# Opening of an eight-core trunk layer: x squared and turned in two halves, eight PSUM banks, VectorE alone taking them out

## The chip, the cores and the metric

The kernel runs as one program on all eight cores of one Trainium2 chip. Nothing passes between the cores: each core computes 32 of the 256 output tokens and reads all weights for itself. The metric is the device time of the slowest core, in microseconds. The median of three timed runs of the kernel before is 496.49 us (496.06 to 496.94).

## The reference, cut to what matters

One pre-norm residual layer with three parallel branches (latent attention, causal pooling, gated linear attention), all float32, 256 tokens of width 2048:

```
h = rmsnorm(x, norm_g)
proj = h @ w_in                       # one wide projection feeds all branches and gates
y_a = mla_branch(...) * silu(z_a)     # latent attention
y_b = pool_branch(u_b, ...) * silu(z_b)   # trailing-window mean minus the token
y_c = gla_branch(...) * silu(z_c)     # gated linear attention
p = einsum('bsnw,nwd->bsnd', stack(y_a, y_b, y_c), w_branch)
merged = sum(sigmoid(gates + b_merge) * p)
out = rmsnorm(x + merged @ w_out, final_norm)
```

The change touches only what comes before the projection: the norm of x, its transposition to hT (channels on partitions, with the gain multiplied in), and the pool mix, which is the pooling window applied to the normed tokens.

## The kernel before, in words

**The stream.** SyncE's queue (SP) loads x in two blocks of 128 tokens (1024 KB each, L326) and then all weights in one fixed order (STREAM, L335) into a ring in SBUF. The first 16 tiles ("a") hold 128 rows of w_in each, 2592 KB; the ring has room for four of them. Tile s may be issued only when TensorE has counted slot_used far enough (ROOM_AFTER), that is, for the fifth "a" tile, when the first has been used.

**The opening.** Each engine has its own list of instructions, written out by hand, with semaphores between them; an engine works strictly down its list.

- ScalarE issues seven small loads (constants, gains, rows, positions and others), then squares both x blocks with a running sum (L675, L677). The square's elementwise output is scratch, put into h_all.
- GpSimd (POOL) waits for both sums and forms 1/sqrt(mean + eps) for both blocks at once (inv_root, L939 and L941), then waits for the positions and computes the rotary angles.
- VectorE makes two diagonal matrices from the two columns of roots (L767), the scaled pooling band (L768) and the scaled causal mask (L770).
- TensorE waits for both x blocks and both diagonals, then multiplies 128x128 blocks of x by the diagonal, which transposes and scales them (L379). Eight groups of four such blocks (two channel tiles, both token blocks) go to three PSUM banks in turn; from the fourth group on each waits until the bank's last content is out.
- Even groups are taken out by ScalarE (L684), odd ones by VectorE (L776), one instruction of 128x256 for each channel tile, with the gain as a per-partition scalar. VectorE then copies the core's own 32 tokens out of hT (h_own, L779).
- TensorE multiplies the 16 blocks of x's second half by the band (L388, the pool mix) into banks 3 to 6; VectorE takes them out with the gain (gained, L788) into poolT.
- TensorE waits for h_own, for the row constants, for all four parts of poolT and for two constants, and then issues the openers: three matmuls of one row by zeros that start the accumulation in banks 2, 3 and 6 (L404).

**The projection of the "a" tiles.** For each of 16 tiles TensorE runs the groups L411 to L423: latent keys and rope keys for all tokens, then the own-token projections from h_own and poolT, and last the keys of the linear attention (L423), which counts slot_used. After each of the first five tiles a small matmul spreads row constants over the partitions (spread_rows, L395) and ScalarE copies them out. After the 16 tiles come the other tiles in the order of the stream; the change touches none of that.

Of the kernel before, what the change touches and what calls it, by code (L numbers as in the profile page):

```python
# [35 lines left out]
CHUNK = 64  # L36
EPS = 1e-6
# [9 lines left out]
KT = D // P  # L47
# [127 lines left out]
def trunk_kernel(nc, x, positions, consts, mask, rows, spread, gains, gate_w, small_w, w_in, mla_w_uq, mla_w_ukT, mla_w_uv,  # L175
# [13 lines left out]
    with ExitStack() as ctx:  # L189
# [3 lines left out]
        def sem(name):  # L193
            return ctx.enter_context(nc.semaphore(name))
# [59 lines left out]
        token_sum = sb("token_sum", [P, P])  # L254
# [22 lines left out]
        token_sum_done, pool_const, ones_set = (sem("token_sum_done"), sem("pool_const"), sem("ones_set"))  # L277
        rows_spread, rows_copied, x_ssq, x_ms = (sem("rows_spread"), sem("rows_copied"), sem("x_ssq"), sem("x_ms"))
        x_rstd, diag_done, band_done, causal_done = (sem("x_rstd"), sem("diag_done"), sem("band_done"), sem("causal_done"))
        xT_ready, hT_even, hT_odd, own_copied = (sem("xT_ready"), sem("hT_even"), sem("hT_odd"), sem("own_copied"))  # L280
# [35 lines left out]
        GLA_BANKS = (1, 2, 0, 3)  # L316
        BRANCH_BANK = (7, 6, 1)
        VC_BANK, YC_BANK, OUT_BANK = 4, 5, 5

        block = ctx.enter_context(nc.Block())  # L320

# [20 lines left out]
        def _(pe):  # L342
# [25 lines left out]
                return h_own[:, kt, :]  # L368


            pe.wait_ge(x_landed[0], 16)
            pe.wait_ge(x_landed[1], 16)
            pe.wait_ge(diag_done, TB)
            for a in range(KT // 2):
                if a >= 3:
                    pe.wait_ge((hT_even, hT_odd)[(a - 3) % 2], 2 * ((a - 3) // 2 + 1))
                for n in range(2):
                    for tb in range(TB):
                        last = mm(bank[a % 3][:, (2 * n + tb) * P:(2 * n + tb + 1) * P], x_tok[:, tb, (2 * a + n) * P:(2 * a + n + 1) * P],  # L379
                                  rstd_diag[:, tb, :], start=True, stop=True)  # L380
                last.then_inc(xT_ready, 1)


            pe.wait_ge(band_done, 1)
            for q in range(4):
                for n in range(4):
                    kt = 4 * q + n
                    last = mm(bank[3 + q][:, n * P:(n + 1) * P], x_tok[:, 1, kt * P:(kt + 1) * P], band_norm, start=True, stop=True)  # L388
                last.then_inc(pool_mixed, 1)

            def spread_rows(n):

                if n:
                    pe.wait_ge(rows_copied, n)
                mm(bank[ROW_BANK], spread_in, row_in[:, n * NCOL:(n + 1) * NCOL], start=True, stop=True).then_inc(rows_spread, 1)  # L395


            pe.wait_ge(own_copied, 1)
            pe.wait_ge(rows_landed, 32)
            pe.wait_ge(poolT_done, 4)  # L400
            pe.wait_ge(ones_set, 1)
            pe.wait_ge(zero_set, 1)
            for b in (OWN_BANK, *K_BANKS):
                mm(bank[b], ones[0:1, 0:P], zero_row, start=True, stop=False)  # L404
            for kt in range(KT):
                first, end = kt == 0, kt == KT - 1
                w = slot("a", kt)[:, 0]
                w_z = w[:, A_ZA:A_Q].rearrange("p (s n) -> p s n", s=3)
                for tb in range(TB):
                    tokens = hT[:, kt, tb * P:(tb + 1) * P]  # L410
                    mm(bank[tb], tokens, w[:, LORA:2 * LORA], start=first, stop=end)  # L411
                    mm(bank[OWN_BANK][:, KR_AT[tb]:KR_AT[tb] + ROPE], tokens, w[:, A_KROPE:A_ZA], start=False, stop=False)  # L412
                for j in range(G4):
                    mm(bank[OWN_BANK][group(j), 0:P], h_own[:, kt, :], w[:, j * P:(j + 1) * P], start=False, stop=False)  # L414
                for j in range(G4):
                    mm(bank[4][group(j), :].rearrange("p (s n) -> p s n", s=2), h_own[:, kt, :], w_z[:, 0:3:2, j * 256:(j + 1) * 256],  # L416
                       start=first, stop=end)
# [244 lines left out]
        def _(act):  # L662
# [9 lines left out]


            act.wait_ge(x_landed[0], 16)
            fn(h_all[:, 0:D], x_tok[:, 0, :], ACT.Square, accum_out=ssq_x[:, 0:1]).then_inc(x_ssq, 1)  # L675
            act.wait_ge(x_landed[1], 16)
            fn(h_all[:, D:2 * D], x_tok[:, 1, :], ACT.Square, accum_out=ssq_x[:, 1:2]).then_inc(x_ssq, 1)  # L677
            act.wait_ge(x_ssq, 2)
            act.wait_ge(gains_landed, 16)
            for a in range(0, KT // 2, 2):  # L680
                act.wait_ge(xT_ready, a + 1)
                for n in range(2):
                    kt = 2 * a + n
                    fn(hT[:, kt, :], bank[a % 3][:, n * SEQ:(n + 1) * SEQ], ACT.Copy, scale=g_norm[:, kt:kt + 1]).then_inc(hT_even, 1)  # L684
            for n in range(R_END // NCOL):
                act.wait_ge(rows_spread, n + 1)
                fn(row_all[:, n * NCOL:(n + 1) * NCOL], bank[7], ACT.Copy).then_inc(rows_copied, 1)
# [71 lines left out]
        def _(dve):  # L759
# [5 lines left out]
            dve.wait_ge(x_rstd, 1)  # L765
            for tb in range(TB):
                v.tensor_scalar(rstd_diag[:, tb, :], ident, rstd_x[:, tb:tb + 1], None, ALU.mult).then_inc(diag_done, 1)  # L767
            v.tensor_scalar(band_norm, bandT, rstd_x[:, 1:2], None, ALU.mult).then_inc(band_done, 1)  # L768
            for tb in range(TB):
                v.tensor_scalar(causal_norm[:, tb, :], causal[:, tb, :], rstd_x[:, tb:tb + 1], None, ALU.mult).then_inc(causal_done, 1)  # L770
            dve.wait_ge(gains_landed, 16)
            for a in range(1, KT // 2, 2):
                dve.wait_ge(xT_ready, a + 1)
                for n in range(2):
                    kt = 2 * a + n
                    v.tensor_scalar(hT[:, kt, :], bank[a % 3][:, n * SEQ:(n + 1) * SEQ], g_norm[:, kt:kt + 1], None, ALU.mult).then_inc(hT_odd, 1)  # L776
            dve.wait_ge(hT_even, KT // 2)
            dve.wait_ge(hT_odd, KT // 2)
            v.tensor_copy(h_own, hT[:, :, SEQ - OWN:SEQ]).then_inc(own_copied, 1)  # L779

            v.tensor_reduce(same_token, ident.rearrange("p (j t) -> p t j", j=G4), AX_X, ALU.add).then_inc(same_done, 1)
# [3 lines left out]
            def gained(dst, src, gains_):  # L785

                n = gains_.shape[1]
                return v.tensor_tensor(dst, src.rearrange("p (k t) -> p k t", k=n), gains_.unsqueeze(2).broadcast_to(list(dst.shape)), ALU.mult)  # L788

            for q in range(4):  # L790
                dve.wait_ge(pool_mixed, q + 1)
                gained(poolT[:, 4 * q:4 * q + 4, :], bank[3 + q], g_norm[:, 4 * q:4 * q + 4]).then_inc(poolT_done, 1)

            def rotate(src, cos, sin, dst, done, n):

# [134 lines left out]
        def _(pool):  # L930
# [1 line left out]
            g.memset(minus_half, -0.5).then_inc(pool_const, 1)  # L932
            pool.wait_ge(pool_const, 1)

            def inv_root(dst, ssq, of, ready, at, mid, at_mid, done):

                n = ssq.shape[1]
                pool.wait_ge(ready, at)
                g.tensor_scalar(ms_tmp[:, 0:n], ssq, 1.0 / of, EPS, ALU.mult, ALU.add).then_inc(mid, 1)  # L939
                pool.wait_ge(mid, at_mid)  # L940
                g.tensor_tensor(dst, ms_tmp[:, 0:n], minus_half[:, 0:n], ALU.pow).then_inc(done, 1)  # L941

            inv_root(rstd_x, ssq_x, D, x_ssq, 2, x_ms, 1, x_rstd)


            count = [0]
# [124 lines left out]
```

## Time and profile before

| what | before |
|---|---|
| median of the timed runs | 496.49 us (496.06 to 496.94) |
| profiled execution, its own time | 500.78 us |
| span of its slowest core (core 6) | 498.6 us; all cores 494.0 to 498.6 |
| PE busy | 326.2 us, 65% of the span |
| PEld, DVE, ACT, POOL busy | 149.2, 39.4, 38.4, 30.8 us |
| DMA packets of SP's queue | 162.27 MB, 96.9% of 16 engines' span |
| mean rate of the core | 327 GB/s |
| chain that ended last | DMA 49%, PE 32%, issue 18% |

PE is TensorE's matmuls and PEld its weight loads, DVE is VectorE, ACT ScalarE, POOL GpSimd, SP SyncE. The span runs from the first to the last instruction of a core; the execution's own time lies a little above the longest span. All times in the views count from the span's start. An engine's busy time says how long it worked, not that the kernel waited for it; the chain of waits follows the end back, step by step, to what released it. PEclk is the share of TensorE's full clock of 2.4 GHz that was granted, so 0.50 is its lower level of 1.2 GHz.

### The profile page before, as it was taken

The page shows a single profiled execution, that of the slowest core. Times are in us where ns is not written, and L with a number is a line of the kernel's source. Part 1 is how long each engine was busy: PE and PEld are TensorE (multiplying, and loading weights), DVE is VectorE, ACT ScalarE, POOL GpSimd, SP SyncE. Part 2 cuts the span into 40 slices and gives each one's busy share as a digit, 9 for nine tenths or more (in the row PEclk, how much of TensorE's full clock was granted, in tenths as well). Part 3 has the DMA queues.
Part 4 walks back from the last instruction along what each step waited for, and adds up shares of the span by engine and source line. Part 5 has one row for each costly group of instructions (what it writes and reads, how often), then busy time and mean ns, then how long its engine had stood idle before and what let it go on. Part 6 is the DMA issues. An engine that isn't in the chain of part 4 may idle for free.

```text
span 498.1 us, 4907 instructions; the slowest of 8 cores (494.0 to 498.6 us)
## 1 busy us (share of the span) xinstructions
PE 326.2 (65%) x2256; PEld 149.2 (30%) x2256; DVE 39.4 (8%) x87; ACT 38.4 (8%) x71; POOL 30.8 (6%) x79
## 2 busy tenths in 40 slices
PE   0699999988795552725858254655679745556545
PEld 0665556644452210202323221111136411111001
DVE  0230000000003000000001000000611101010000
ACT  2300020000002000000020000000620000000000
POOL 0078400000001000000000000000000000000000
PEclk9989999989798795966879666567666856567786
DMA  8999999999999999999999999999999999999992
GB/s 231 322 337 327 328 334 330 343 336 345 324 343 337 330 347 342 329 338 346 341 328 353 331 344 339 335 343 330 330 345 318 329 335 345 338 329 346 341 313 110
DMA packets 13479, 162.99 MB, mean 327 GB/s; under 512 B 1529, under 2 KB 2942, under 8 KB 6542
## 3 DMA queue, kind: packets, MB, share of 16 engines
q1 hardware_dynamic: 12832, 162.27, 96.9%
q10 hardware_dynamic: 626, 0.40, 0.3%
q8 instruction: 17, 0.28, 0.2%
q14 instruction: 4, 0.03, 0.0%
HBM read 162.41 MB, written 0.26 MB: 327 GB/s over the span
## 4 chain that ended last, share of the span: by engine, by line
DMA 49%; PE 32%; issue 18%; ACT 1%; POOL 0%; SPq 0%; POOLq 0%; DVE 0%; DVEq 0%; ACTq 0%
DMA ring<-w_in_dram 38%; PE bank L411 6%; PE bank L423 5%; DMA ring<-mla_w_uv_dram 5%; PE bank L448 4%; DMA ring<-w_branch_dram 4%; PE bank L416 2%; DMA x_tok<-x_dram 2%; PE bank L379 2%; PE bank L359 2%; PE bank L421 1%; PE bank L395 1%; PE bank L414 1%; PE bank L412 1%; PE bank L607 1%
## 5 line engine op out<-in xcount | busy, mean ns | idle before, releaser
L448 PE MATMUL bank<-ring,h_own 128*32 128x512 f32 x384 | 71.3, 813 | 0.0
L442 PE MATMUL bank<-h_all,ring 128*16 128x256 f32 x32 | 14.1, 536 | 76.5 <-DMA ring<-w_in_dram 76.5
L411 PE MATMUL bank<-ring,h_all 128*128 128x512 f32 x64 | 38.9, 692 | 7.5 <-DMA ring<-w_in_dram 7.5
L642 PE MATMUL bank<-ring,h_all 128*32 128x512 f32 x112 | 20.8, 886 | 18.5 <-DMA ring<-w_out_dram 18.0
L423 PE MATMUL bank<-h_all,ring 128*128 128x256 f32 x128 | 31.9, 392 | 0.0
L448 PEld LDWEIGHTS bank<-ring,h_own 128*32 128x32 f32 x384 | 20.9, 147 | 35.2 <-issue 34.4
L442 PEld LDWEIGHTS bank<-h_all,ring 128*16 128x16 f32 x32 | 2.0, 102 | 86.5 <-DMA ring<-w_in_dram 81.1
L423 PEld LDWEIGHTS bank<-h_all,ring 128*128 128x128 f32 x128 | 23.0, 189 | 9.1 <-issue 6.6
L444 PE MATMUL bank<-ring,h_own 128*32 128x256 f32 x128 | 25.6, 551 | 0.0
L359 PE MATMUL bank<-ring,ycT 128*32 128x512 f32 x64 | 13.5, 988 | 12.1 <-DMA ring<-w_branch_dram 12.1
L379 PE MATMUL bank<-rstd_diag,x_tok 128*128 128x128 f32 x64 | 9.3, 319 | 16.5 <-DVE rstd_diag L767 16.5
L412 PEld LDWEIGHTS bank<-ring,h_all 128*128 128x128 f32 x64 | 13.4, 209 | 17.8 <-issue 17.8
L359 PE MATMUL bank<-ring,ybT 128*32 128x512 f32 x64 | 13.0, 952 | 6.9 <-DMA ring<-w_branch_dram 6.9
L416 PE MATMUL bank<-ring,h_own 128*32 128x512 f32 x128 | 17.4, 614 | 0.0
L359 PE MATMUL bank<-ring,h_all 128*32 128x256 f32 x128 | 11.5, 511 | 7.1 <-DMA ring<-w_in_dram 6.3
L359 PE MATMUL bank<-ring,yaT 128*32 128x512 f32 x64 | 11.9, 882 | 6.0 <-DMA ring<-w_branch_dram 6.0
L411 PEld LDWEIGHTS bank<-ring,h_all 128*128 128x128 f32 x64 | 11.3, 211 | 14.0 <-DMA ring<-w_in_dram 9.1
L379 PEld LDWEIGHTS bank<-rstd_diag,x_tok 128*128 128x128 f32 x64 | 9.1, 234 | 16.5 <-issue 16.5
L642 PEld LDWEIGHTS bank<-ring,h_all 128*32 128x32 f32 x112 | 3.8, 142 | 34.2 <-DMA ring<-w_out_dram 25.8
L955 POOL TENSOR_SCALAR scan_mem<-scan_mem 128x96 f32<-128x96 f32 x29 | 13.1, 452 | 2.5
L1011 POOL TENSOR_TENSOR zc<-zc,row_all 128x256 f32<-128x256 f32 x1 | 0.7, 727 | 187.8 <-ACT zc L727 187.8
L412 PE MATMUL bank<-ring,h_all 128*128 128x64 f32 x64 | 11.5, 264 | 0.0
(192 smaller groups left out, 258.6 us busy)
## 6 DMA issues: line engine op xcount, KB each, us to landing
ring<-w_in_dram SPq DMA_DIRECT2D x16, 3592.0 KB, 26.2
ring<-w_in_dram SPq DMA_DIRECT2D x16, 2592.0 KB, 20.7
ring<-w_branch_dram SPq DMA_DIRECT2D x12, 2048.0 KB, 25.7
ring<-w_out_dram SPq DMA_DIRECT2D x7, 2048.0 KB, 28.0
ring<-w_in_dram SPq DMA_DIRECT2D x8, 1024.0 KB, 23.7
ring<-mla_w_uq_dram SPq DMA_DIRECT2D x4, 768.0 KB, 22.7
x_tok<-x_dram SPq DMA_DIRECT2D x2, 1024.0 KB, 10.2
ring<-mla_w_ukT_dram SPq DMA_DIRECT2D x1, 2048.0 KB, 29.1
```

The costliest lines, as they stand in the source:

```text
L359: last = mm(dst[group(j), 0:width], stationary(kt, j), w[:, t, j * width:(j + 1) * width], start=kt == 0 and not opened, stop=kt == n * kt ...
L379: last = mm(bank[a % 3][:, (2 * n + tb) * P:(2 * n + tb + 1) * P], x_tok[:, tb, (2 * a + n) * P:(2 * a + n + 1) * P], rstd_diag[:, tb, :], ...
L395: mm(bank[ROW_BANK], spread_in, row_in[:, n * NCOL:(n + 1) * NCOL], start=True, stop=True).then_inc(rows_spread, 1)
L411: mm(bank[tb], tokens, w[:, LORA:2 * LORA], start=first, stop=end)
L412: mm(bank[OWN_BANK][:, KR_AT[tb]:KR_AT[tb] + ROPE], tokens, w[:, A_KROPE:A_ZA], start=False, stop=False)
L416: mm(bank[4][group(j), :].rearrange("p (s n) -> p s n", s=2), h_own[:, kt, :], w_z[:, 0:3:2, j * 256:(j + 1) * 256], start=first, stop=end)
L423: last = mm(bank[K_BANKS[h // 2]][:, h % 2 * SEQ:(h % 2 + 1) * SEQ], w[:, A_K + h * G_DK:A_K + (h + 1) * G_DK], hT[:, kt, :], start=False, ...
L442: mm(bank[LR_BANK][0:G_RANK, 0:SEQ], w[:, 0:G_RANK], hT[:, kt, :], start=first, stop=end)
L444: mm(bank[ZC_BANK][group(j), 0:256], h_own[:, kt, :], w[:, G_ZC + j * 256:G_ZC + (j + 1) * 256], start=first, stop=end)
L448: last = mm(bank[GATE_BANKS[n]][group(j), :], h_own[:, kt, :], w[:, at:at + NCOL], start=first, stop=end)
L642: last = mm(bank[OUT_BANK][group(j), :], mT[:, kt % 4, group(kt // 4)], w[:, t, j * NCOL:(j + 1) * NCOL], start=False, stop=False)
L955: step(g.tensor_scalar(o, i0, s0, None, op0))
```

## The change

ScalarE's two squares write their scratch to mixT, and the second waits for the first. POOL forms the two roots one after the other, each as soon as its own sum is there. VectorE makes the first diagonal before the second root exists. TensorE turns x block by block: the 16 channel tiles of block 0 into banks 0, 1, 4, 5, those of block 1 into banks 2, 3, 6, 7, four tiles to a bank, with no wait for a bank. VectorE alone takes all eight banks out, one instruction of 128x512 each, with the gains broadcast. The pool mix goes into block 0's four banks and waits for each to be taken out. The openers wait for hT_done 8 in place of h_own, the row constants and poolT; the wait for half of poolT stands before the first tile, the waits for h_own and the rest of poolT inside it, and the wait for the row constants before the first spread_rows. VectorE's two small constants (same_token, token_sum) move behind poolT. ScalarE takes none of these banks out any more.

```diff
+        TURN_BANKS = ((0, 1, 4, 5), (2, 3, 6, 7))
...
-            pe.wait_ge(x_landed[0], 16)
-            pe.wait_ge(x_landed[1], 16)
-            pe.wait_ge(diag_done, TB)
-            for a in range(KT // 2):
-                if a >= 3:
-                    pe.wait_ge((hT_even, hT_odd)[(a - 3) % 2], 2 * ((a - 3) // 2 + 1))
-                for n in range(2):
-                    for tb in range(TB):
-                        last = mm(bank[a % 3][:, (2 * n + tb) * P:(2 * n + tb + 1) * P], x_tok[:, tb, (2 * a + n) * P:(2 * a + n + 1) * P],
-                                  rstd_diag[:, tb, :], start=True, stop=True)
-                last.then_inc(xT_ready, 1)
+            for tb in range(TB):
+                pe.wait_ge(x_landed[tb], 16)
+                pe.wait_ge(diag_done, tb + 1)
+                for q in range(4):
+                    for n in range(4):
+                        kt = 4 * q + n
+                        last = mm(bank[TURN_BANKS[tb][q]][:, n * P:(n + 1) * P], x_tok[:, tb, kt * P:(kt + 1) * P], rstd_diag[:, tb, :], start=True, stop=True)
+                    last.then_inc(xT_ready, 1)
...
             pe.wait_ge(band_done, 1)
             for q in range(4):
+                pe.wait_ge(hT_done, q + 1)
                 for n in range(4):
                     kt = 4 * q + n
-                    last = mm(bank[3 + q][:, n * P:(n + 1) * P], x_tok[:, 1, kt * P:(kt + 1) * P], band_norm, start=True, stop=True)
+                    last = mm(bank[TURN_BANKS[0][q]][:, n * P:(n + 1) * P], x_tok[:, 1, kt * P:(kt + 1) * P], band_norm, start=True, stop=True)
...
                 if n:
                     pe.wait_ge(rows_copied, n)
+                else:
+                    pe.wait_ge(rows_landed, 32)
...
-            pe.wait_ge(own_copied, 1)
-            pe.wait_ge(rows_landed, 32)
-            pe.wait_ge(poolT_done, 4)
+            pe.wait_ge(hT_done, 8)
...
+            pe.wait_ge(poolT_done, 2)
             for kt in range(KT):
...
+                if first:
+                    pe.wait_ge(own_copied, 1)
+                    pe.wait_ge(poolT_done, 4)
...
             act.wait_ge(x_landed[1], 16)
-            fn(h_all[:, D:2 * D], x_tok[:, 1, :], ACT.Square, accum_out=ssq_x[:, 1:2]).then_inc(x_ssq, 1)
-            act.wait_ge(x_ssq, 2)
-            act.wait_ge(gains_landed, 16)
-            for a in range(0, KT // 2, 2):
-                act.wait_ge(xT_ready, a + 1)
-                for n in range(2):
-                    kt = 2 * a + n
-                    fn(hT[:, kt, :], bank[a % 3][:, n * SEQ:(n + 1) * SEQ], ACT.Copy, scale=g_norm[:, kt:kt + 1]).then_inc(hT_even, 1)
+            act.wait_ge(x_ssq, 1)
+            fn(mixT, x_tok[:, 1, :], ACT.Square, accum_out=ssq_x[:, 1:2]).then_inc(x_ssq, 1)
...
+            def turned(tb, q):
+
+                dve.wait_ge(xT_ready, 4 * tb + q + 1)
+                gained(hT[:, 4 * q:4 * q + 4, tb * P:(tb + 1) * P], bank[TURN_BANKS[tb][q]], g_norm[:, 4 * q:4 * q + 4]).then_inc(hT_done, 1)
+
+            diagonal(0)
+            dve.wait_ge(gains_landed, 16)
+            turned(0, 0)
+            turned(0, 1)
+            diagonal(1)
             v.tensor_scalar(band_norm, bandT, rstd_x[:, 1:2], None, ALU.mult).then_inc(band_done, 1)
+            turned(0, 2)
+            turned(0, 3)
             for tb in range(TB):
                 v.tensor_scalar(causal_norm[:, tb, :], causal[:, tb, :], rstd_x[:, tb:tb + 1], None, ALU.mult).then_inc(causal_done, 1)
...
+            for q in range(4):
+                turned(1, q)
+            dve.wait_ge(hT_done, 8)
             v.tensor_copy(h_own, hT[:, :, SEQ - OWN:SEQ]).then_inc(own_copied, 1)
...
-            inv_root(rstd_x, ssq_x, D, x_ssq, 2, x_ms, 1, x_rstd)
+            for tb in range(TB):
+                inv_root(rstd_x[:, tb:tb + 1], ssq_x[:, tb:tb + 1], D, x_ssq, tb + 1, x_ms, tb + 1, x_rstd, tb)
```

## Rows read from the trace of the kernel before

**Rows 1.** The page's slices: the span in 40 equal parts, busy tenths and GB/s.
```profile
DMA  8999999999999999999999999999999999999992
GB/s 231 322 337 327 328 334 330 343 336 345 324 343 337 330 347 342 329 338 346 341 328 353 331 344 339 335 343 330 330 345 318 329 335 345 338 329 346 341 313 110
```

**Rows 2.** The list of cores: span and mean granted TensorE clock.
```profile
core 5: 498.1 us, clock 0.784
core 6: 498.6 us, clock 0.807
```

**Rows 3.** The chain of waits of core 6: start us, us, what.
```profile
16.85 10.13 PE bank L379 x64
26.98 3.57 PE bank L388 x32
...
31.57 4.20 PE bank L404 x6
35.76 2.00 PE bank L411 x2
...
41.88 1.92 PE bank L423 x8
...
79.53 0.86 PE bank L411 x2
...
85.42 0.86 PE bank L411 x2
...
103.14 24.82 DMA ring<-w_in_dram
```

**Rows 4.** DMA issues of core 6: count, KB each, median us from issue to landing.
```profile
ring<-w_in_dram SPq DMA_DIRECT2D x16, 2592.0 KB, 20.3
...
gain<-gains_dram ACTq DMA_DIRECT2D x1, 14.0 KB, 13.1
```

**Rows 5.** Stretches of core 6: busy us of each engine, PEclk, DMA share, GB/s.
```profile
10.00:36.00 26.00, 18.14 (x103) 15.18 (x104) 7.80 (x20) 6.66 (x12) 8.41 (x22) 0.94 0.99 321
34.00:36.00 2.00, 2.00 (x4) 0.50 (x3) 0.00 (x0) 0.00 (x0) 1.66 (x5) 0.50 1.01 342
42.00:50.00 8.00, 8.00 (x55) 4.62 (x55) 0.00 (x0) 0.60 (x1) 6.65 (x17) 1.00 0.85 278
44.00:46.00 2.00, 2.00 (x7) 0.76 (x7) 0.00 (x0) 0.60 (x1) 1.66 (x5) 1.00 0.71 160
50.00:100.00 50.00, 50.00 (x373) 28.73 (x375) 0.00 (x0) 4.04 (x6) 6.42 (x17) 1.00 1.00 329
105.00:145.00 40.00, 32.54 (x244) 18.54 (x243) 0.00 (x0) 0.00 (x0) 0.00 (x0) 0.96 1.00 338
```

**Rows 6.** Waits of SP, core 6, first 60 us: total us, times, longest us.
```profile
SPq L335 <- PE bank L423: 52.8, 3, 39.2
```

**Rows 7.** The same waits of SP on core 5.
```profile
SPq L335 <- PE bank L423: 50.0, 3, 36.4
```

**Rows 8.** A stretch of core 5, same columns as rows 5.
```profile
42.00:50.00 8.00, 8.00 (x52) 4.26 (x53) 0.00 (x0) 1.19 (x2) 6.65 (x17) 1.00 1.00 325
```

**Rows 9.** Timeline of core 6: start us, us, engine, line, instruction.
```profile
9.30 1.91 ACT L675 ACTIVATE h_all<-x_tok 128x2048 f32<-128x2048 f32 x1 [3.79 <-DMA x_tok<-x_dram]
...
15.39 0.72 POOL L941 TENSOR_TENSOR stat<-stat 128x2 f32<-128x2 f32 x1
16.22 0.48 DVE L767 TENSOR_SCALAR rstd_diag<-const,stat 128x128 f32<-128x128 f32 x2 [14.57 <-POOL stat L941]
```

**Rows 10.** Groups by line and shape, core 6, first 36 us: busy us, mean ns.
```profile
L776 DVE TENSOR_SCALAR h_all<-bank,gain 128x256 f32<-128x256 f32 x8 | 3.5, 479 | 7.2 <-PE bank L379 7.2
...
L788 DVE TENSOR_TENSOR mixT<-bank,gain 128x512 f32<-128x512 f32 x4 | 2.5, 680 | 0.0
```

**Rows 11.** Stretches of core 7, same columns as rows 5.
```profile
42.00:50.00 8.00, 8.00 (x54) 4.24 (x54) 0.00 (x0) 0.60 (x1) 6.59 (x16) 1.00 0.99 374
...
105.00:145.00 40.00, 30.94 (x243) 17.95 (x242) 0.00 (x0) 0.00 (x0) 0.00 (x0) 1.00 1.00 338
```

More of the change, by code:

```diff
@@ L279, in trunk_kernel @@
         x_rstd, diag_done, band_done, causal_done = (sem("x_rstd"), sem("diag_done"), sem("band_done"), sem("causal_done"))
-        xT_ready, hT_even, hT_odd, own_copied = (sem("xT_ready"), sem("hT_even"), sem("hT_odd"), sem("own_copied"))
+        xT_ready, hT_done, own_copied = (sem("xT_ready"), sem("hT_done"), sem("own_copied"))
         pool_mixed, poolT_done, za_done, zb_silu = (sem("pool_mixed"), sem("poolT_done"), sem("za_done"), sem("zb_silu"))
@@ L674, in _ @@
             act.wait_ge(x_landed[0], 16)
-            fn(h_all[:, 0:D], x_tok[:, 0, :], ACT.Square, accum_out=ssq_x[:, 0:1]).then_inc(x_ssq, 1)
+            fn(mixT, x_tok[:, 0, :], ACT.Square, accum_out=ssq_x[:, 0:1]).then_inc(x_ssq, 1)
             act.wait_ge(x_landed[1], 16)
-            fn(h_all[:, D:2 * D], x_tok[:, 1, :], ACT.Square, accum_out=ssq_x[:, 1:2]).then_inc(x_ssq, 1)
-            act.wait_ge(x_ssq, 2)
-            act.wait_ge(gains_landed, 16)
-            for a in range(0, KT // 2, 2):
-                act.wait_ge(xT_ready, a + 1)
-                for n in range(2):
-                    kt = 2 * a + n
-                    fn(hT[:, kt, :], bank[a % 3][:, n * SEQ:(n + 1) * SEQ], ACT.Copy, scale=g_norm[:, kt:kt + 1]).then_inc(hT_even, 1)
+            act.wait_ge(x_ssq, 1)
+            fn(mixT, x_tok[:, 1, :], ACT.Square, accum_out=ssq_x[:, 1:2]).then_inc(x_ssq, 1)
             for n in range(R_END // NCOL):
@@ L764, in _, with gained, diagonal @@
             dve.wait_ge(const_landed, 16)
-            dve.wait_ge(x_rstd, 1)
-            for tb in range(TB):
-                v.tensor_scalar(rstd_diag[:, tb, :], ident, rstd_x[:, tb:tb + 1], None, ALU.mult).then_inc(diag_done, 1)
+            def gained(dst, src, gains_):
+                n = gains_.shape[1]
+                return v.tensor_tensor(dst, src.rearrange("p (k t) -> p k t", k=n), gains_.unsqueeze(2).broadcast_to(list(dst.shape)), ALU.mult)
+            def diagonal(tb):
+                dve.wait_ge(x_rstd, tb + 1)
+                v.tensor_scalar(rstd_diag[:, tb, :], ident, rstd_x[:, tb:tb + 1], None, ALU.mult).then_inc(diag_done, 1)
+            def turned(tb, q):
[6 more added lines that the diff above has]
+            diagonal(1)
             v.tensor_scalar(band_norm, bandT, rstd_x[:, 1:2], None, ALU.mult).then_inc(band_done, 1)
+            turned(0, 2)
+            turned(0, 3)
             for tb in range(TB):
                 v.tensor_scalar(causal_norm[:, tb, :], causal[:, tb, :], rstd_x[:, tb:tb + 1], None, ALU.mult).then_inc(causal_done, 1)
[L771 to L778, printed above, removed]
+            for q in range(4):
+                turned(1, q)
+            dve.wait_ge(hT_done, 8)
             v.tensor_copy(h_own, hT[:, :, SEQ - OWN:SEQ]).then_inc(own_copied, 1)
+            for q in range(4):
+                dve.wait_ge(pool_mixed, q + 1)
+                gained(poolT[:, 4 * q:4 * q + 4, :], bank[TURN_BANKS[0][q]], g_norm[:, 4 * q:4 * q + 4]).then_inc(poolT_done, 1)
             v.tensor_reduce(same_token, ident.rearrange("p (j t) -> p t j", j=G4), AX_X, ALU.add).then_inc(same_done, 1)
@@ L783, in _ @@
             v.tensor_copy(token_sum.rearrange("p (j t) -> p j t", j=G4), same_token.unsqueeze(1).broadcast_to([P, G4, OWN])).then_inc(token_sum_done, 1)
[L785 to L792, printed above, removed]
             def rotate(src, cos, sin, dst, done, n):
@@ L933, in _, with inv_root @@
             pool.wait_ge(pool_const, 1)
-            def inv_root(dst, ssq, of, ready, at, mid, at_mid, done):
+            def inv_root(dst, ssq, of, ready, at, mid, at_mid, done, first=0):
                 n = ssq.shape[1]
+                ms = ms_tmp[:, first:first + n]
                 pool.wait_ge(ready, at)
-                g.tensor_scalar(ms_tmp[:, 0:n], ssq, 1.0 / of, EPS, ALU.mult, ALU.add).then_inc(mid, 1)
+                g.tensor_scalar(ms, ssq, 1.0 / of, EPS, ALU.mult, ALU.add).then_inc(mid, 1)
                 pool.wait_ge(mid, at_mid)
-                g.tensor_tensor(dst, ms_tmp[:, 0:n], minus_half[:, 0:n], ALU.pow).then_inc(done, 1)
-            inv_root(rstd_x, ssq_x, D, x_ssq, 2, x_ms, 1, x_rstd)
+                g.tensor_tensor(dst, ms, minus_half[:, 0:n], ALU.pow).then_inc(done, 1)
+            for tb in range(TB):
+                inv_root(rstd_x[:, tb:tb + 1], ssq_x[:, tb:tb + 1], D, x_ssq, tb + 1, x_ms, tb + 1, x_rstd, tb)
             count = [0]
```

## The prediction

> **What bounds the kernel now.** I read the page's slices first: the row DMA stands at 9 in 38 of the 40 slices, at 8 in the first and 2 in the last, and GB/s lies near 335 between the first slice and the last two [rows 1]. The kernel streams 163 MB of weights once, so I took the transfers as the bound and every engine as a follower, and asked the other views one thing: does anything in the opening stop the stream? The list of cores gives the end: core 6 is last with 498.6 us, core 5 next with 498.1 [rows 2]. The profiled execution took 500.78 us, 2.2 us around that span; the median of the timed runs is 496.49, so 4.3 us (0.9%) less; differences found in the trace are carried over as they are.
>
> The chain of waits shows the opening as one line of TensorE work: the turns of x at 16.85, the pool mix at 26.98, the openers at 31.57, the first tile of the stream at 35.76; that tile's last group ends at 43.81 (41.88 + 1.92) [rows 3]. From 103.14 on the chain is transfers: TensorE has caught up. What counts of the opening is when tile 0 is given back. The ring holds four 2592 KB tiles [rows 4]; the fifth may be issued only when tile 0 is used. Two x blocks (128 x 2048 x 4 bytes, 1024 KB each) and four tiles are 12.7 MB. The first three slices of 12.5 us move (231 + 322 + 337) x 12.46 = 11.1 MB by 37.4 us, and the other 1.6 MB at 327 GB/s last to about 42 us, 43 with the small constants [rows 1]. SP's longest wait is 39.2 us on core 6 and 36.4 us on core 5 [rows 6, 7], so core 6 got its room 2.8 us later, just too late: its rate falls to 160 GB/s in 44 to 46 us, and over 42 to 50 us it is 278 against 338 when it streams undisturbed (105 to 145 us) [rows 5]. The loss is (338 - 278) x 8 / 338 = 1.4 us. Core 5 has 325 in the same 8 us, by the same sum 0.3 us [rows 8]. The change can win back about this and nothing else of the opening.
>
> **The change, part by part.**
> *First half early.* Today the turns wait for both halves; afterwards block 0 is squared (from 9.30 us, 1.91 and a short read of the sum, so to 11.3), rooted on POOL (a small instruction and one of 0.72, both again for block 1) and made into one diagonal (half of 0.48), ready at about 12.8 us [rows 9]. The new wait of block 1's square for block 0's (one scratch for both) is met before block 1 has landed; behind POOL's added pair stands only the angle chain, which waits for a late transfer anyway. It has 32 matmul records; the pool mix has as many of the same shape in 3.57 us without a stall [rows 3], so block 0 is turned from 12.9 to 16.5. Block 1's square and root end as before, so its diagonal stands near 16.5 (before, the two began at 16.22). So TensorE goes on with block 1 to about 20.2 and, if hT_done allows, with the pool mix to about 23.8.
>
> *Eviction by VectorE alone.* Away go 8 ScalarE and 8 VectorE instructions (479 ns each on VectorE); in come 8 of the form that already takes out the pool mix, 128x512 in 680 ns [rows 10], so 5.4 us. The first cannot start before the gains, which land 13.1 us after an issue in the second microsecond [rows 4], at some 14.3 us. Behind that wait stand block 1's diagonal and the band matrix, and TensorE behind them; but two evictions end at 15.7, before the root of block 1. Then diagonal and band (0.5 together), two evictions (to about 18.2), the small causal pair and four more: 21.3, or 0.7 after the last turn, whichever is later; with h_own 21.8. The bank waits that held TensorE before (10.13 us for 64 records against 2 x 3.57) are gone, since eight banks need none. ScalarE loses its share and has nothing else to do before the rows.
>
> *Openers before poolT.* The pool mix's new waits (hT_done 1 to 4), with the openers and the whole stream queued behind them, are met by 18.2. Its evictions run one behind it and end near 24.7. The openers now want only hT_done 8, so they start at about 24 instead of 31.57; poolT_done 2 is met before they end, poolT_done 4 and own_copied long before the middle of tile 0. The wait for the row constants moves behind tile 0 and is met there. If the openers and tile 0 cost what they did (31.57 to 43.81 = 12.2 us, part of it at a granted clock of 0.50, the 1.2 GHz level [rows 5]), tile 0 is back at 36.3, 7.5 us sooner. Bounds: at 0.50 throughout, the two 128x512 pairs take 2.00 us against 0.86 [rows 3], and tile and openers at most 17 us: 41; at full clock about 9: 33. Either is ahead of the 43 us at which the stream runs out.
>
> *What 7.5 us of TensorE are worth.* Nothing later in the stream: while TensorE lags (50 to 100 us) core 6 streams 329 GB/s, and when it waits for tiles (105 to 145) 338, both at a DMA share of 1.00 [rows 5]. I cost the difference at nothing, since no idle transfer engine stands behind it; if it were the lag after all, it would be 2.7% of the some 30 us by which the lag is shorter, 0.8 us. So the price of the stall is the sum: core 6 gains between 0 and 1.4 us. But core 5, which had no such stall, is only 0.5 us behind; the slowest core improves by 0.5.
>
> There is a second reason for less than 1.4. Over the 8 us in which core 6 has 278, core 7 has 374, against 338 in 105 to 145 us [rows 5, 11], which is (374 - 338) x 8 / 338 = 0.85 us won by the neighbour. Two thirds of the loss were not lost to the pair, and core 7 will give them back. The Trainium skill, HBM Reference, section Specifications (TRN2), says why: the two cores of a domain share its bandwidth, and one alone goes well above its share. The trace agrees (374 beside 278, 338 beside 338). By that rule the pair as a whole gets back only (1.42 - 0.85) / 2 = 0.3 us a core, and the sum would read 496.2.
>
> Sum: 498.6 becomes 498.1, the profiled time 500.3, the median 496.0.
>
> **The rivals.**
> *A, the forecast:* a stall of one core goes, the next core sets the end: 496.0, own range 495.5 to 496.9.
> *B, the whole stall comes back in time:* if in the timed runs the core that ends last is the one that stalled, or several cores stall, 1.4 us come back: 495.1. For it: core 6 is last, and its stall is 1.4 us. Against: core 5 shows 0.3 at most and ends only 0.5 us before it [rows 2, 8].
> *C, slower, a full queue streams worse:* with TensorE ahead sooner, three or four tiles are queued from 36 us on. With four queued at the start (10 to 36 us) core 6 had 321 GB/s, 5% under 338 [rows 5]. If depth were the cause, the 56 us from 44 to 100 would lose 2.8 us: 499.3. It decides once the queue is never below three tiles. Against: at 105 to 145 us TensorE waits for every tile, so the queue is as full, and the rate is 338; the early stretch also carries the small constants.
> *D, slower, TensorE's clock:* TensorE reaches the stream sooner. A tile takes 5.89 us at full clock (79.53 to 85.42) against 2592 KB / 338 = 7.85 us of transfer, so the lag closes by 2 us a tile, and 7.5 us are four tiles: it waits from about 72 instead of 103.14 [rows 3]. If those waits drop it to 0.50, a tile takes 11.8 us, 3.9 more than its transfer; after some six tiles in a row the three tiles in hand are used up, and each further one costs 3.9: 500.4. Against: at 105 to 145 us, with just these waits, the granted clock is 0.96, and the share of DMA stays 1.00 [rows 5]. [...]
> *E, it does not do what it says:* VectorE's 14 instructions hold TensorE, and tile 0 comes back near 43 as before: 496.5.
>
> **How the numbers follow.** Two medians of this kernel can be told apart from about 0.2%, 1.0 us; 495.5 to 497.5 is no change. Chances: A 0.60, E 0.06, B 0.23, C 0.05, D 0.03, and 0.03 that the order of the cores on the shared memory falls out worse by over 1 us. Faster is B, 0.23; same is A and E, 0.66; slower 0.11. The range reaches B's whole price and a little for the 0.8 us that I set at nothing, 494.8, and upward a microsecond, 497.4; C and D lie outside.
>
> **What would show it.** Right: the first group of matmuls on block 0 near 12.8; openers near 24; tile 0's last group ending near 36; SP's longest wait down from 39.2 to about 32 us; no core under 300 GB/s in 42 to 50 us; the first wait of TensorE for a tile near 72; rates at 50 to 145 us as before. Wrong: a rate from 50 us on that differs from before by over 1% on all cores (C or the 0.8 us), a clock near 0.50 from 72 to 140 us with tiles late (D), openers after 29 us (E), or a time under 495.5 with rates unchanged from 50 us on (B).

## The result and the profile after

The changed kernel takes 493.89 us (median of 13 runs, 492.98 to 496.26); the kernel before takes 495.74 (13 runs, 494.23 to 498.79; the three from before the forecast are among them, and the ten others have a median of 495.4). The ratio is 0.9963, 95% interval 0.9948 to 0.9979: faster by 0.37%, some 1.8 us. In two later sets, each with its own runs of the kernel before, the same file gave 0.9954 (0.9938 to 0.9970) and 0.9973 (0.9954 to 0.9993). The forecast was "no change", 496.0 us, with a range of 494.8 to 497.4; the measured time lies below it.

The opening did what the prediction said. These pieces of the chain of waits of core 6 answer to [rows 3] (start us, us, what):

```profile
13.15 9.63 PE bank L378 x64
22.78 3.57 PE bank L387 x32
26.35 2.77 PE bank L403 x6
29.12 1.06 PE bank L411 x2
...
33.29 1.93 PE bank L426 x8
...
56.67 21.64 DMA ring<-w_in_dram
78.36 1.13 PE bank L411 x2
```

The turns begin at 13.15 instead of 16.85, the openers at 26.35 instead of 31.57, and tile 0 is given back at 33.29 + 1.93 = 35.2 instead of 43.8 us. The first transfer in the chain ends TensorE's wait at 78.36.

What the stream made of it, on the same core (the columns of [rows 5]):

```profile
42.00:50.00 8.00, 8.00 (x54) 4.16 (x52) 0.00 (x0) 0.60 (x1) 6.65 (x17) 1.00 0.96 332
44.00:46.00 2.00, 2.00 (x20) 1.22 (x22) 0.00 (x0) 0.04 (x1) 1.66 (x5) 1.00 1.09 375
50.00:100.00 50.00, 45.59 (x342) 25.62 (x340) 0.00 (x0) 3.44 (x5) 5.59 (x15) 1.00 1.01 345
105.00:145.00 40.00, 31.84 (x255) 18.43 (x248) 0.00 (x0) 0.00 (x0) 0.00 (x0) 1.00 0.99 343
```

The hole at 44 to 46 us (160 GB/s in [rows 5]) is gone, and 50 to 100 us, which was 2.7% under 105 to 145, is level with it. The page's slices answer to [rows 1]; the core is 4, now the slowest. (The slices of [rows 1], and the busy times, packets and chain shares in the table of the time before, are those of core 5, span 498.1 us, and not of core 6.)

```profile
DMA  8999999999999999999999999999999999999992
GB/s 238 318 341 332 351 332 337 344 343 337 342 348 339 334 360 348 337 345 341 352 346 334 354 334 336 336 351 336 340 343 326 329 347 340 340 346 332 344 323 95
```

And the list of cores (span, mean granted clock), for [rows 2]:

```profile
core 4: 492.1 us, clock 0.780
core 5: 491.6 us, clock 0.771
...
core 7: 488.9 us, clock 0.809
```

SP's waits (line, total us, times, longest us) on core 6 and then on core 4, where TensorE had a part of 30 to 42 us at the 1.2 GHz level (granted clock 0.79 over the stretch), answer to [rows 6, 7]:

```profile
SPq L336 <- PE bank L426: 50.9, 4, 30.5
...
SPq L336 <- PE bank L426: 54.1, 4, 33.7
```

SP's longest wait is the ruler for all that follows. It begins at about 4.6 us (43.8 - 39.2 in [rows 3, 6]) and ends when tile 0 is given back and the fifth tile issued. In the changed kernel it lies between 29.0 and 33.7 us on the eight cores, in the kernel before between 35.3 and 39.2.

### The profile page after: what moved, and what is told of

Its sections match the earlier page's. It is cut to its first block, busy times and chain, and to the rows that moved or that the text cites. A ratio compares the mean times of both kernels' runs of the same rounds, so it can differ in the third digit from the quotient of the medians.

```text
span 492.1 us, 4903 instructions; the slowest of 8 cores (488.9 to 492.1 us)
## 1 busy us (share of the span) xinstructions
PE 330.2 (67%) x2256; PEld 148.0 (30%) x2256; DVE 41.4 (8%) x87; ACT 35.0 (7%) x63; POOL 31.3 (6%) x81
## 4 chain that ended last, share of the span: by engine, by line
DMA 50%; PE 30%; issue 18%; ACT 1%; POOL 0%; POOLq 0%; SPq 0%; DVE 0%; DVEq 0%; ACTq 0%
DMA ring<-w_in_dram 41%; PE bank L451 5%; PE bank L411 5%; DMA ring<-mla_w_uv_dram 4%; PE bank L426 4%; DMA ring<-w_branch_dram 4%; PE bank L378 2%; PE bank L419 2%; PE bank L360 2%; DMA x_tok<-x_dram 2%; PE bank L445 1%; PE bank L396 1%; PE bank L532 1%; PE bank L424 1%; PE bank L610 1%
## 5 line engine op out<-in xcount | busy, mean ns | idle before, releaser
L451 PE MATMUL bank<-ring,h_own 128*32 128x512 f32 x384 | 78.6, 888 | 0.0
L411 PE MATMUL bank<-ring,h_all 128*128 128x512 f32 x64 | 37.9, 675 | 11.6 <-DMA ring<-w_in_dram 11.6
L451 PEld LDWEIGHTS bank<-ring,h_own 128*32 128x32 f32 x384 | 22.4, 156 | 39.3 <-issue 38.6
L645 PE MATMUL bank<-ring,h_all 128*32 128x512 f32 x112 | 22.6, 950 | 17.2 <-DMA ring<-w_out_dram 16.7
L447 PE MATMUL bank<-ring,h_own 128*32 128x256 f32 x128 | 27.3, 579 | 0.0
L412 PEld LDWEIGHTS bank<-ring,h_all 128*128 128x128 f32 x64 | 13.2, 206 | 17.0 <-issue 17.0
L419 PE MATMUL bank<-ring,h_own 128*32 128x512 f32 x128 | 17.5, 619 | 0.0
L411 PEld LDWEIGHTS bank<-ring,h_all 128*128 128x128 f32 x64 | 10.5, 203 | 19.5 <-DMA ring<-w_in_dram 14.4
L360 PE MATMUL bank<-ring,ybT 128*32 128x512 f32 x64 | 10.4, 783 | 6.9 <-DMA ring<-w_branch_dram 6.8
L810 DVE COPY mixT<-bank 128x512 f32<-128x512 f32 x2 | 1.3, 684 | 120.7 <-PE bank L426 120.7
```

What stands on the lines that cost most here:

```text
L360: last = mm(dst[group(j), 0:width], stationary(kt, j), w[:, t, j * width:(j + 1) * width], start=kt == 0 and not opened, stop=kt == n * kt ...
L447: mm(bank[ZC_BANK][group(j), 0:256], h_own[:, kt, :], w[:, G_ZC + j * 256:G_ZC + (j + 1) * 256], start=first, stop=end)
L451: last = mm(bank[GATE_BANKS[n]][group(j), :], h_own[:, kt, :], w[:, at:at + NCOL], start=first, stop=end)
L645: last = mm(bank[OUT_BANK][group(j), :], mT[:, kt % 4, group(kt // 4)], w[:, t, j * NCOL:(j + 1) * NCOL], start=False, stop=False)
```

## The experiments

The names of the theories stand in the expectations: S, only a stream that runs out costs; L, every microsecond by which TensorE lags costs rate; N, the first profile of before was an unlucky one; P, what an edit gives goes by its share of TensorE's time; Q, a queue with few tiles streams slower even if it never empties. One table first. "Wait" is SP's longest wait, from the shortest core to the longest; the GB/s are means of the eight cores' stretches, with the lowest core in brackets; the ratio is to the kernel before of the same set.

| run | wait, us | 42-50 us | 50-75 us | ratio (95%) |
|---|---|---|---|---|
| before_again | 35.3-38.8 | 319 (214) | 329 | 0.9992 (0.9978-1.0007) |
| after_again | 29.2-33.9 | 343 (337) | 342 | 0.9954 (0.9938-0.9970) |
| delay_1 | 32.7-33.9 | 339 (332) | 343 | 0.9953 (0.9935-0.9971) |
| delay_2 | 36.6-37.9 | 303 (232) | 326 | 1.0007 (0.9992-1.0022) |
| old_openers | 31.7-34.9 | 330 (319) | 341 | 0.9957 (0.9938-0.9976) |
| early_openers | 32.7-37.0 | 336 (299) | 334 | 0.9982 (0.9960-1.0004) |
| late_room | 36.6-41.0 | 271 (166) | 319 | 1.0006 (0.9979-1.0032) |
| room_3 | 29.0-32.7 | 338 (327) | 333 | 1.0008 (0.9986-1.0030) |
| after_third | 29.0-34.0 | 332 (327) | 336 | 0.9973 (0.9954-0.9993) |
| room_3_late | 29.3-34.2 | 333 (319) | 334 | 0.9991 (0.9970-1.0012) |

**Both kernels again.** before_again is the kernel before, after_again the changed one, without an edit.

> The kernel before, unchanged, as a floor for all ratios of this study. Theory S (only a stall of the stream costs: a tile whose room comes too late) and theory L (every microsecond by which TensorE lags behind the stream costs a little rate) both expect a ratio of 1.000, within 0.002. What the profile adds: S expects the cores whose tile 0 is back after 43 us, and their neighbours, to be the only ones under 330 GB/s in 42 to 75 us; L expects all cores at some 2% under their own later rate in 50 to 75 us; theory N (the first profile of before was an unlucky execution and half of its lower rate is chance) expects 338 to 341 GB/s in 100 to 480 us here, as in the profile of after.

> The changed kernel, unchanged. S, L: 0.9963 again, between 0.995 and 0.998. N: nearer to 1, 0.998 to 0.999. No core under 325 GB/s in 42 to 50 us by S and L.

Measured: 495.54 and 493.90 us, the times that S and L both expect. The second profile of before shows the loss more plainly than the first. Core 4, the transfers of 36 to 50 us in 40 slices (busy tenths and GB/s):

```profile
DMA  3999859899796996953100000009909939489649
GB/s 119 355 415 415 296 178 533 237 415 296 296 355 237 415 355 237 415 237 142 59 0 0 0 0 0 0 0 474 474 0 415 533 118 652 178 178 533 237 118 533
```

The queue runs out in the slices before 43 us and nothing moves until about 45.4. Tile 0 had been given back at 43.1 (the timeline has its last group at 41.15 + 1.99). So here the transfer starts 2.3 us after its issue; on five other stalled cores it was 0.8 to 2.1 us. The deadline for giving tile 0 back is not the end of the queue, 42 to 43 us, but one to two us ahead of it. The stretch of 42 to 50 us on cores 4, 5, 6 and 7 of that run:

```profile
42.00:50.00 8.00, 8.00 (x56) 4.53 (x54) 0.00 (x0) 0.60 (x1) 6.57 (x17) 1.00 0.66 214
...
42.00:50.00 8.00, 8.00 (x54) 4.16 (x52) 0.00 (x0) 0.60 (x1) 6.65 (x17) 1.00 0.88 333
...
42.00:50.00 8.00, 8.00 (x55) 4.46 (x54) 0.00 (x0) 0.79 (x2) 6.64 (x17) 1.00 1.00 356
...
42.00:50.00 8.00, 8.00 (x53) 4.33 (x53) 0.00 (x0) 1.20 (x2) 6.65 (x17) 1.00 0.94 297
```

The DMA share (the number ahead of GB/s) is under 0.95 on three of the four: idle engines on cores 4, 5 and 7, not on one core. N holds for a part: over 150 to 480 us the first profile of before has 337.9 GB/s on the mean of the cores, this one 340.6 and the changed kernel 340.2, so 0.7% of what the first pair of traces shows belongs to that one execution, which took 500.78 us, longer than any of the 13 timed runs. The loss at 42 to 75 us is in both. L's sign is there as well: at 50 to 75 us every core of before_again runs 2% or more under its own rate at 105 to 145 us, also cores 0 to 3, which waited only 35.3 to 35.9 us and have no hole. Core 2, for one:

```profile
50.00:75.00 25.00, 25.00 (x192) 13.91 (x191) 0.00 (x0) 3.44 (x5) 4.64 (x12) 1.00 0.99 332
...
105.00:145.00 40.00, 32.59 (x242) 18.58 (x241) 0.55 (x1) 0.55 (x2) 0.00 (x0) 0.96 1.00 346
```

So more than an empty queue costs here, against S.

**How much lag is free.** In the changed kernel the pool mix's products are issued twice (delay_1) or three times (delay_2); the added ones compute nothing new.

```
             for q in range(4):
                 pe.wait_ge(hT_done, q + 1)
+                for again in range(1):        # delay_2: range(2)
+                    for n in range(4):
+                        kt = 4 * q + n
+                        mm(bank[TURN_BANKS[0][q]][:, n * P:(n + 1) * P], x_tok[:, 1, kt * P:(kt + 1) * P], band_norm, start=True, stop=True)
```

> The changed kernel with the pool mix's 16 block products issued twice, so TensorE reaches the openers some 3.7 us later and tile 0 comes back at 36.5 to 41.5 us in place of 32.7 to 37.9. S: still before the queued transfers run out (about 42 us on most cores), so within 0.3 us of the changed kernel, ratio 0.996 to 0.997. L: half of the gain goes, 0.9 us, ratio 0.998.

> The changed kernel with the pool mix's block products issued three times, 7.4 us later: tile 0 back at 40 to 45 us, on average 2 us later than in the kernel before. S: most cores stall a little, 1 to 3 us, ratio 1.000 to 1.004 against the kernel before. L: 7.4 us of lag cost 1.8 us in all, linear, ratio 1.000 with no core showing a dip under 300 GB/s in 42 to 50 us.

Measured: 494.02 and 496.24 us beside 493.90 for after_again. The first 3.7 us of TensorE's time, which lengthen SP's longest wait by 2.8 us on the mean of the cores, cost nothing that shows (0.1 us, -1.2 to 1.2; L's ratio of 0.998 lies outside delay_1's interval). Both together cost 2.3 us (1.2 to 3.6), and cores 1, 3 and 4 fall under 300 GB/s, which L didn't expect. That is a threshold and not a slope, against L. SP's waits on core 4 of delay_1 and on core 3 of delay_2, with the stretch of 42 to 50 us of each:

```profile
SPq L336 <- PE bank L430: 54.3, 4, 33.9
42.00:50.00 8.00, 8.00 (x70) 4.13 (x62) 0.00 (x0) 0.60 (x1) 6.65 (x17) 1.00 1.00 343
```

```profile
SPq L336 <- PE bank L430: 51.5, 3, 37.9
42.00:50.00 8.00, 8.00 (x55) 4.36 (x54) 0.00 (x0) 0.60 (x1) 6.62 (x17) 1.00 0.69 232
```

Four microseconds of waiting lie between a full stream and one with a third of its time idle. The edge of the hole can be read from all twelve traces: each of the 15 rows of 42 to 50 us under 310 GB/s is of a core whose longest wait was 36.4 us or more. Of the other nine cores with such waits eight sat beside one of the fifteen. The lower rate at 50 to 75 us begins earlier, in this set between the 33.9 us of delay_1 and the 35.3 us of before_again.

**One half of the change at a time.** old_openers is the changed kernel with the openers' three old waits put back; early_openers is the kernel before with the openers' waits moved as in the change, and the pool mix in banks 3, 4, 5 and 7 so that the openers' bank is free.

```
 # old_openers, ahead of the openers
+            pe.wait_ge(own_copied, 1)
+            pe.wait_ge(rows_landed, 32)
+            pe.wait_ge(poolT_done, 4)
 # early_openers, against the kernel before
-            pe.wait_ge(own_copied, 1)
-            pe.wait_ge(rows_landed, 32)
-            pe.wait_ge(poolT_done, 4)
+            pe.wait_ge(hT_even, KT // 2)
+            pe.wait_ge(hT_odd, KT // 2)
+            pe.wait_ge(poolT_done, 1)
...
+                if first:
+                    pe.wait_ge(own_copied, 1)
+                    pe.wait_ge(poolT_done, 4)
```

> The changed kernel with one part undone: the openers wait again for h_own, the row constants and all of poolT. Openers about 1 us later than in the changed kernel, tile 0 back at 34 to 39 us. Theory S (loss begins only where the room for the fifth tile comes after about 40 us): whole gain kept, ratio 0.995 to 0.997 against the kernel before. Theory P (the openers' wait is a part of the gain in proportion to its microsecond of some five): ratio 0.9965, a fifth of the gain lost, 0.4 us.

> The kernel before with that part alone: openers wait only for hT and the first part of poolT, the pool mix in banks 3, 4, 5 and 7; the waits for h_own and the rest of poolT stand inside tile 0. Tile 0 back about 1 us sooner, 38.1 to 42 us. S: the cores beyond 40 us become fewer and their loss 1 us shorter, ratio 0.997 to 0.999. P: a fifth of the gain, 0.9991.

Measured: 0.9957 and 0.9982. The halves and the eviction by VectorE alone, which start the turns 3.7 us sooner on core 6, carry the gain; the openers' waits, about one microsecond (openers at 25.1 to 27.1 us in old_openers, 24.0 to 26.3 in the changed kernel), add nothing to it that shows. Put on the kernel before, the openers' part brings six cores under 36.4 us of wait and leaves two over it (core 5 with 37.0 us and 309 GB/s, core 7 with 36.9 us and 299), and the time lies between the two kernels, its interval just reaching no change. That fits S: what counts is which cores get under the edge. The times don't exclude P, whose 0.9965 and 0.9991 lie inside the two intervals.

**The room alone.** TensorE's list stays that of the changed kernel; only the fifth tile is issued one tile later.

```
 PLACE, ROOM_AFTER = ring_places()
+ROOM_AFTER[4] = 2
```

> The changed kernel with SP alone altered: the fifth tile is issued when tile 1 is used, not tile 0, so some 7 us later, at 40 to 45 us; TensorE's list is untouched and all later tiles are issued as in the changed kernel. Theory S: the room of one tile is the cause, so the stall of the kernel before is back without any lag of TensorE: 260 to 320 GB/s in 42 to 50 us on most cores, the gain gone, ratio 0.999 to 1.001. Theory L (TensorE's lag behind the stream lowers the rate): gain kept, 0.996.

Measured: 499.34 us, 2.8 us (2.0 to 3.7) more than old_openers in the same set, which stands for the changed kernel here (its ratio of 0.9957 is that kernel's; the changed kernel itself was not run in this set). Nothing that TensorE, VectorE or ScalarE does in the opening differs, and the gain is gone: a late fifth tile is enough to lose it. The run doesn't give the loss of the kernel before in size, since the fifth tile comes later than there (waits of 36.6 to 41.0 us against 35.3 to 39.2), and the profiled execution is the slowest of its twelve, 501.13 us. The list of cores of its profile and, of cores 2, 3 and 4, the stretch of 42 to 50 us:

```profile
core 0: 499.3 us, clock 0.774
core 1: 498.1 us, clock 0.786
core 2: 493.3 us, clock 0.810
core 3: 497.6 us, clock 0.809
core 4: 491.4 us, clock 0.823
core 5: 496.9 us, clock 0.806
...
42.00:50.00 8.00, 8.00 (x53) 4.36 (x53) 0.00 (x0) 1.19 (x2) 6.64 (x17) 1.00 0.98 387
42.00:50.00 8.00, 8.00 (x71) 4.29 (x63) 0.00 (x0) 0.60 (x1) 6.57 (x17) 1.00 0.54 179
42.00:50.00 8.00, 8.00 (x53) 4.06 (x52) 0.00 (x0) 0.68 (x2) 6.63 (x17) 1.00 1.02 405
44.00:46.00 2.00, 2.00 (x7) 0.89 (x6) 0.00 (x0) 0.13 (x1) 1.66 (x4) 1.00 0.03 8
```

The last line is core 3 at 44 to 46 us: 8 GB/s. Cores 0, 1, 3 and 5 stalled (182, 226, 179 and 166 GB/s, deeper than the 260 to 320 that S expected), and they end last, at 497 to 499 us; their neighbours 2 and 4 streamed at 387 and 405 meanwhile and end at 493 and 491. Cores 0 and 1 stalled together, so neither won anything, and they end last of all. A late fifth tile alone also brings the low rate behind the hole: 50 to 75 us fall to 319 GB/s on the mean of the cores (314 to 323), at a DMA share of 0.99.

**Does a thin queue cost?** room_3 holds the ring to three tiles from the seventh tile on; room_3_late does so only from the eleventh, when TensorE has caught up.

```
 PLACE, ROOM_AFTER = ring_places()
+for _s in range(6, 16):        # room_3_late: range(10, 16)
+    ROOM_AFTER[_s] = max(ROOM_AFTER[_s], _s - 2)
```

> The changed kernel with SP issuing tiles 6 to 15 of the first 16 one tile later, so three tiles in hand in place of four, as where TensorE lags; each is still issued 3.5 us or more before the one ahead of it has landed. S: nothing is late, ratio 0.995 to 0.997 and 338 to 343 GB/s in 50 to 100 us. Theory Q (a thin queue streams slower even where it never runs dry): 325 to 333 GB/s in 50 to 75 us, 0.6 to 1 us, ratio 0.997 to 0.999.

> The changed kernel as it is, the yardstick for the other run of this set on the same chip. All theories: ratio to the kernel before 0.994 to 0.997.

> The changed kernel with the ring held to three tiles only from the eleventh tile on (tiles 10 to 15 are issued when all but two of the tiles ahead of them are used), that is from about 80 us, when TensorE has caught up and uses a tile some 6 us after it lands. Tiles 6 to 9, which the run with three tiles throughout also held back, come as in the changed kernel. Theory S (only an empty queue costs): room comes with more than a tile, over 8 us, still to be transferred, so no core runs dry and the time is that of the changed kernel in the same set, within 0.7 us; the loss with three tiles throughout then came from the cores that ran dry while TensorE lagged (core 7 in the look at it). Theory Q (a queue of three tiles streams slower even where it never empties): about 75 to 130 us at 2% less, 1 us or more lost of the gain, and 105 to 145 us under 338 GB/s on the mean of the cores.

Measured: 498.73 us, 2.2 us (1.2 to 3.6) over old_openers; and 502.54 beside 501.35 for after_third, 1.2 us (0.4 to 1.9) more. In room_3 a core ran dry again, core 7 at 54 to 62 us:

```profile
54.00:62.00 8.00, 8.00 (x69) 4.35 (x71) 0.00 (x0) 0.60 (x1) 1.22 (x4) 1.00 0.76 251
...
core 7: 495.9 us, clock 0.763
```

It is the last of that profile's cores; the others end at 490.3 to 493.3. So far S would do. But room_3 also brings back a trait of the kernel before: the seventh and later tiles are issued about as late as there. The seventh waits until the fourth tile is used in room_3, and until the third is used in the kernel before and in the changed kernel (after_again). These groups end that tile on core 2 of the three, at 54.4, 54.8 and 47.5 us:

```profile
52.44 1.99 PE L428 MATMUL bank<-h_all,ring 128*128 128x256 f32 x8
...
52.77 1.99 PE L423 MATMUL bank<-h_all,ring 128*128 128x256 f32 x8
...
45.53 1.99 PE L426 MATMUL bank<-h_all,ring 128*128 128x256 f32 x8
```

On the eight cores it is 54.4 to 58.0 us in room_3 and 53.6 to 58.1 before. So with the fifth and sixth tile early the gain is gone as well (ratio 1.0008). A late fifth tile is enough to lose the gain, late tiles behind it are too, and these runs don't tell to which of them the kernel before lost its time. room_3_late loses too, and in its profile no core runs dry: 75 to 100 us have 335.5 GB/s on the mean and 105 to 145 have 337.9, against 334.8 and 338.1 in after_third. S expected no loss and is wrong there; Q expected 2% less rate at 75 to 130 us, and the rates don't show it. The two traces can hardly decide, since the profiled executions took 502.82 and 503.06 us, the slower one without the edit. That a three-tile queue costs something is shown by the times; by what mechanism stays open.

## Why the prediction was wrong

**Base.** The forecast was 496.49 less 0.5. Run beside the changed kernel, the kernel before took 495.74. So 0.75 of the 2.1 us between 496.0 and 493.89 are the base, and 1.35 the change: 1.85 us measured where 0.5 were forecast.

**Right: the opening.** Block 0's first products at 13.15 (12.8 forecast), VectorE at 690 ns per eviction (680 from [rows 10]), SP's longest wait on core 6 at 30.5 (32), tile 0 back at 35.2 (36.3), no core under 300 GB/s in 42 to 50 us (lowest 330), TensorE first waiting for a tile at 71.2 (72). Two errors in it cancelled. The timeline of core 6 (for [rows 9]):

```profile
12.72 0.29 DVE L770 TENSOR_SCALAR rstd_diag<-const,stat 128x128 f32<-128x128 f32 x1 [11.07 <-POOL stat L948]
...
13.15 9.63 PE L378 MATMUL bank<-rstd_diag,x_tok 128*128 128x128 f32 x64 [13.15 <-DVE rstd_diag L770]
...
15.30 0.69 DVE L765 TENSOR_TENSOR h_all<-bank,gain 128x512 f32<-128x512 f32 x1 [2.30 <-PE bank L378]
16.94 0.69 DVE L765 TENSOR_TENSOR h_all<-bank,gain 128x512 f32<-128x512 f32 x1 [0.94 <-PE bank L378]
...
21.03 0.69 DVE L765 TENSOR_TENSOR h_all<-bank,gain 128x512 f32<-128x512 f32 x1 [0.20 <-PE bank L378]
21.92 0.69 DVE L765 TENSOR_TENSOR h_all<-bank,gain 128x512 f32<-128x512 f32 x1 [0.20 <-PE bank L378]
```

VectorE waits for TensorE before seven of its eight evictions of the turns, so the eviction by one engine is hidden. But the turns take 9.63 us for 64 records, as they took 10.13 before, and not 2 x 3.57: the first groups come 1.64 us apart (15.30 to 16.94), the later ones 0.89 (21.03 to 21.92). The bank waits to which the prediction put the slow turns were not what held them; what the halves gave is the earlier start. In return openers and tile 0 took 8.9 us here instead of 12.2, at a granted clock of 1.00 where it was 0.72 before.

**Wrong, the step that failed: "core 5, which had no such stall, is only 0.5 us behind; the slowest core improves by 0.5".** This term should have been 1.5 to 2.2 us. It failed in three places, and what the runs show in its place is one late core in one execution and up to four in another, a rate that stays low behind 50 us on most cores, and a time set by the last core, whichever that is.

First, the deadline. The prediction took 42 to 43 us, the end of the queued data, and so saw core 6 alone as late. That sum took core 5's slices for core 6's; core 6's own begin with 224, 308 and 331 GB/s, 10.8 MB, and by the same sum its queue lasted to about 43.4 us. With 0.8 to 2.3 us from issue to the first data the edge lies at 36.4 us of wait, some 41 us, and core 5 with its 36.4 [rows 7] stood on it: it has no hole, while core 7 of before_again with the same wait has one (297 GB/s at a share of 0.94). In another execution of the same kernel four cores were at or over it (38.8, 38.5, 36.6 and 36.4 in before_again).

Second, the window. The loss was read from 42 to 50 us alone and the rest "cost at nothing", with 0.8 us if it were lag. The same trace of before has, for cores 5 and 6 and then core 3, the stretch of 50 to 75 us:

```profile
50.00:75.00 25.00, 25.00 (x191) 13.56 (x190) 0.00 (x0) 3.44 (x5) 5.39 (x15) 1.00 0.99 328
...
50.00:75.00 25.00, 25.00 (x163) 13.30 (x162) 0.00 (x0) 3.30 (x5) 6.42 (x17) 1.00 1.00 323
...
50.00:75.00 25.00, 25.00 (x190) 13.95 (x180) 0.00 (x0) 3.44 (x5) 4.89 (x13) 1.00 1.00 345
```

Against their 341, 338 and 341 at 105 to 145 us, core 5 loses (341 - 328) x 25 / 341 = 0.95 us there and core 6 (338 - 323) x 25 / 338 = 1.1, beside 0.4 and 1.4 at 42 to 50; core 3 gains 0.3 and loses 0.4 at 42 to 50. That is 1.3, 2.5 and about nothing, and they end at 498.1, 498.6 and 494.0; the spread of 4.6 us is only in part this. delay_1 shows that this is not the lag as such (SP's longest wait 33.3 us on the mean of the cores against 30.5 in after_again, rate 343), late_room that it comes with a late fifth tile, also on cores 2 and 4, which had no hole. room_3 shows that later tiles, issued as late as before, cost as much, so "nothing later in the stream" was wrong too. Why engines with a share of 0.99 move 5% less in these 25 us is not settled.

Third, the maximum over cores. The prediction noted that the neighbour wins what the stalled core loses, and took this as a reason for a smaller gain. For the mean of the cores it is; for the time, which is that of the last core, it is not: the stalled core pays its whole hole, and which core that is changes from execution to execution. The spans of all runs that the comparison uses, as medians of the mean core and of the last core:

| set | kernel | mean core | last core |
|---|---|---|---|
| 1 | before | 491.8 | 494.0 |
| 1 | after_again | 490.9 | 491.8 |
| 1 | delay_2 | 492.5 | 494.5 |
| 2 | before | 494.4 | 496.2 |
| 2 | old_openers | 493.2 | 494.7 |
| 2 | late_room | 494.2 | 497.2 |
| 3 | before | 498.4 | 500.6 |
| 3 | after_third | 497.9 | 499.1 |

The mean core wins 0.5 to 1.2 us, the last one 1.5 to 2.2. More than half of the gain in time, in two of three sets, is that the cores end closer together.

**The rivals.** B (several cores stall, the stall comes back in time) was the mechanism, at 0.23 and priced too low at 1.4 us, which was core 6's hole alone. C did not come: with tiles queued from 34 us on, 42 to 100 us run at 340 to 342 GB/s on the mean of the cores. D did not: the granted clock at 105 to 145 us is 0.96 to 1.00 on every core, though TensorE now waits from 71 us on. The Trainium skill, TensorE: Matmul & The Clock Gate, section "HAM oscillation", has each tile start at the lower level in a loop whose compute is shorter than its wait for data. Here a tile's work takes about 6 us and the wait ahead of it 1.4 to 1.8 us (core 6, 105 to 145 us), so these traces don't test it. E did not: the openers start at 26.35.

## What to carry to other kernels

Where a ring of buffers feeds a stream that sets the time, an engine's delay costs nothing that shows until it makes a buffer late (here waits up to 33.9 us), and from there the rate behind it and soon the whole hole (from 36.4); read the edge from the longest wait of the issuing queue on every core, and take the start of a transfer, not its issue, against the end of the queue. A loss on one core that its neighbour wins back does not shrink in the time, since the last core sets it; so price such a stall on the worst core and over the stretch behind it too. And repeat a profile before calling a core clean: which cores stalled differed between two executions of one kernel.

## What the runs showed of the hardware

A part of a stalled core's bandwidth goes to its neighbour at once, here about a third and a quarter: 405 GB/s over 8 us on core 4 beside 166 on core 5, 387 beside 179 on cores 2 and 3 (late_room), 340 to 346 on every core at 105 to 145 us of that run. The Trainium skill, HBM Reference, section Specifications (TRN2), gives about 425 GB/s for a core that streams alone; in 44 to 46 us of that run, with 0 and 8 GB/s on their neighbours, cores 4 and 2 moved 425 and 446, so over 2 us the trace lies near that figure.

The first data of a 2592 KB tile came 0.8 to 2.3 us after its room was free, on six stalled cores (43.1 to 45.4 us on core 4 of before_again, 45.0 to 45.8 on core 1 of late_room).

The turns of x go at 1.64 us for 8 records at first and at 0.89 from the fourth group on, while the granted clock reads 1.00, the 2.4 GHz level, in both stretches (13 to 17 and 17 to 22.6 us); the factor, 1.84, is near the 2 between the clock's two levels, and TensorE had been idle until 13.15, but the granted clock doesn't show it; what holds the first groups wasn't tried.
